# RMS norms summed by one matmul with ones, and another order of the first stage, in a transformer layer

### What is the reference?

```python
def rms_norm(x, g):
    y = x * lax.rsqrt(jnp.mean(x * x, axis=-1, keepdims=True) + EPS)
    return y * g
def swiglu(x, w1, w3, w2):
    return (jax.nn.silu(x @ w1) * (x @ w3)) @ w2

x = x + 0.5 * swiglu(rms_norm(x, ffn1_norm), ffn1_w1, ffn1_w3, ffn1_w2)   # width 2816
h = rms_norm(x, mix_norm)
c_q, c_kv, k_pe, q_s, k_s, v_s = split(h @ w_in)
y_mla = mla_attention(rms_norm(c_q, q_norm) @ w_uq, rms_norm(c_kv, kv_norm) @ w_ukv, k_pe) @ w_o_mla
y_swa = swa_attention(q_s, k_s, v_s, rel_bias, sinks) @ w_o_swa
g_mla, g_swa = split(sigmoid(h @ w_gate))
x = x + (g_mla * y_mla + g_swa * y_swa) @ w_out
x = x + 0.5 * swiglu(rms_norm(x, ffn2_norm), ffn2_w1, ffn2_w3, ffn2_w2)
return rms_norm(x, final_norm)
```

### What does the change do?

- All norms of x: `acc` starts from EPS*D/128, one f32 matmul of a 128x128 tile of ones with `acc` gives the sum in every partition, ScalarE takes exp(-0.5*ln(sum/D)) with a preloaded table, and VectorE corrects it over the full width (`newton`). The diagonal and the spread are gone.
- The kv norm goes the same way through `lat_half`. The q norm keeps its column sums, but its factor is applied in the score's exponential scale, so the q latents are split unscaled.
- First stage: x tiles lead on SyncE's queue, the first two weight units come in halves (one of them from ScalarE's queue) and are split into the space of `end_hi` and `end_lo`; both products advance together in pairs of tiles; four matmuls on zeros run ahead; VectorE adds the first norm's squares; the first norm's sum stands after the third product.
- The copies of the rotary key to the other heads move from VectorE to GpSimd.
- The final norm: one or two ones-matmuls for each half, VectorE alone makes the output tiles, and they are sent in other pieces over two queues.

```diff
-              + [("latent", 3, 0), ("root", 0, "kv"), ("latent", 3, 1), ("spread", 0, "kv"), ("latent", 4, 0),
-                 ("round", 0, "kv"), ("latent", 4, 1), ("rest", 0, "kv")] + halves("kpe", 0)
-              + [("sum", 0, "q"), ("uk", 0, 0), ("uk", 1, 0), ("root", 0, "q"), ("uk", 2, 0), ("uk", 3, 0),
-                 ("spread", 0, "q"), ("uv", 0, 0), ("round", 0, "q"), ("uv", 1, 0), ("rest", 0, "q"), ("uv", 2, 0),
+              + [("latent", 3, 0), ("root", 0, "kv"), ("rest", 2, "q"), ("latent", 3, 1), ("scale", 0, "kv"),
+                 ("latent", 4, 0), ("round", 0, "kv"), ("rest", 3, "q"), ("latent", 4, 1), ("rest", 0, "kv"),
+                 ("kpe", 0, 0), ("rest", 4, "q"), ("kpe", 0, 1), ("sum", 0, "q"), ("uk", 0, 0), ("uk", 1, 0),
+                 ("root", 0, "q"), ("uk", 2, 0), ("uk", 3, 0), ("uv", 0, 0), ("uv", 1, 0), ("uv", 2, 0),
                  ("uv", 3, 0), ("uq", 0, 0)])
     later = [("uq", h, 0) for h in range(1, MH)]
     for t in range(2 * KD - 1):
         later += halves("gate", t)
-    cost = dict(latent=12, kpe=12, sum=2, root=3, spread=6, round=0, rest=5, uk=8, uv=7, uq=10, gate=12)
+    cost = dict(latent=12, kpe=12, sum=4, root=3, scale=4, round=0, rest=2, uk=8, uv=7, uq=10, gate=12)
...
+            def first_loads():
+                def x_tiles(*tiles):
+                    for k in tiles:
+                        sp.dma_start(x[:, k, :], x_t[:, k, :]).then_inc(x_in[k], 16)
+                x_tiles(0, 1)
+                first_load(sp, 1, 0)
+                x_tiles(2, 3)
+                first_load(sp, 0, 1)
+                x_tiles(4, 5)
+                first_load(sp, 1, 1)
+                x_tiles(6, 7)
+                load(ffn1_w1[1], 2)
+                for to, of in ((one, ones), (idn, ident)):
+                    sp.dma_start(to.ap(), of).then_inc(early_in, 16)
+                load(ffn1_w3[1], 3)
+                for to, of in ((hot, onehot), (rel, rel_table)):
+                    sp.dma_start(to.ap(), of).then_inc(rel_in, 16)
+                for to, of in ((rope_sb, rope), (mask_sb, mask), (sink, sinks)):
...
-                pool.memset(acc[:, n % 2, :], 0.0).then_inc(acc_clear, 1)
+                if n == NORM_X2:
+                    pool.wait_ge(lat_scaled, 1)
+                pool.memset(acc[:, n % 2, :], EPS_PART if n in X_NORMS else 0.0).then_inc(acc_clear, 1)
...
+                elif kind == "uk":
+                    for h in range(max(2 * t, 1), 2 * t + 2):
+                        alone(kpe_ready, h + 2)
+                        pool.wait_ge(kpe_ready, 2)
+                        pool.tensor_copy(km[NOPE:P, h, :], km[NOPE:P, 0, :]).then_inc(kpe_ready, 1)
...
+            def x_norm_root(n):
+                nc.scalar.preload_act_table_set(LOG_EXP)
+                act.wait_ge(ss_ready, X_NORMS.index(n) + 1)
+                nc.scalar.activation(rms[:, :], bank[RMS_BANK][:, :], ACT.Ln, scale=1.0 / D).then_inc(x_log, 1)
+                act.wait_ge(x_log, X_NORMS.index(n) + 1)
+                nc.scalar.activation(rms[:, :], rms[:, :], ACT.Exp, scale=-0.5).then_inc(x_root, 1)
+
+            def ffn_program(u, g, fb, of, n, layer):
                 for p, nf in enumerate(PARTS):
                     def up(i):
                         up_tile(u, g, fb, 0, i)
                         up_tile(u + 2, g + 2, fb + 1, 1, i)
                     if p == 0:
 
-                        for j in range(3):
-                            split_hi(u + j + SPLIT)
+                        if u:
+                            split_hi(u + SPLIT)
+                            split_hi(u + 1 + SPLIT)
+                        x_norm_root(of)
+                        nc.scalar.preload_act_table_set("exp_and_others")
                         for j in range(2):
                             act.wait_ge(grp_read, g + 2 * j + 1)
                             nc.scalar.activation(silu[:, j, :], a_rms[:, j, :], ACT.Tanh, scale=0.5)\
                                 .then_inc(tanh_done, 1)
-                            if j == 1:
-                                split_hi(u + 3 + SPLIT)
+                            split_hi(u + 2 + j + SPLIT)
...
+            first_x_hi(0)
+            first_piece_hi(0, 0)
+            first_x_hi(1)
+            first_piece_hi(1, 0)
+            first_x_hi(2, 3)
+            first_piece_hi(0, 1)
+            first_x_hi(4, 5)
+            first_piece_hi(1, 1)
+            first_x_hi(6, 7)
             for k in range(KD):
-                act.wait_ge(x_in[k], 16)
-                scale_hi(0, k)
-                if k == 0:
-                    act.wait_ge(staged_in[0], 16)
-                    nc.scalar.activation(w_hi[:, 0, halves[1]], staged[:, 0, halves[1]], ACT.Copy).then_inc(hi_done, 1)
-                if k == 3:
-                    split_hi(1)
-                if k >= 1:
-                    square_free(NORM_X1, k - 1)
-                    square(NORM_X1, x[:, k - 1, :], k - 1)
-            square_free(NORM_X1, KD - 1)
-            square(NORM_X1, x[:, KD - 1, :], KD - 1)
-            ffn_program(0, 0, 0, NORM_MIX, 1)
+                if k == 1:
+                    split_hi(2)
+                nc.scalar.activation(first_sq[k], x[:, k, :], ACT.Square).then_inc(sq_done, 1)
+            split_hi(3)
...
+            def root_end(half):
+                r = rms[:, half_cols(half)]
+                act.wait_ge(end_summed, half + 1)
+                nc.scalar.activation(r, bank[END_SUM[half]][:, 0:HALF], ACT.Ln, scale=1.0 / D)\
+                    .then_inc(x_log, 1)
+                act.wait_ge(x_log, len(X_NORMS) + half + 1)
+                nc.scalar.activation(r, r, ACT.Exp, scale=-0.5).then_inc(end_root, 1)
...
-            def rstd_columns(n):
-
-                step = 3 * n
...
+            def newton(r, sums, half_squared, step, done, signal):
+                nc.vector.tensor_tensor(half_squared, r, r, ALU.mult).then_inc(step, 1)
+                dve.wait_ge(step, 2 * done + 1)
+                nc.vector.scalar_tensor_tensor(out=half_squared, in0=sums, scalar=-0.5 / D, in1=half_squared,
+                                               op0=ALU.mult, op1=ALU.mult).then_inc(step, 1)
+                dve.wait_ge(step, 2 * done + 2)
+                nc.vector.scalar_tensor_tensor(out=r, in0=half_squared, scalar=1.5, in1=r, op0=ALU.add, op1=ALU.mult)\
+                    .then_inc(signal, 1)
+                dve.wait_ge(signal, done + 1)
+
+            def make_rms(n):
+                m = X_NORMS.index(n)
+                dve.wait_ge(x_root, m + 1)
+                newton(rms[:, :], bank[RMS_BANK][:, :], root_sq[:, :], x_root_step, m, rms_ready)
...
+                        make_rms(n)
+                        read_a(g, 0, 0)
+                        finish_silu(fb, 0, 0)
+                        read_b(g + 1, fb, 0, 0)
+                        split_lo(u + 2 + SPLIT)
+                        read_a(g + 2, 1, 0)
+                        split_lo(u + 3 + SPLIT)
+                        finish_silu(fb + 1, 1, 0)
+                        read_b(g + 3, fb + 1, 1, 0)
...
+            first_piece_lo(0, 0)
+            scale_lo(0, 1)
+            first_piece_lo(1, 0)
+            scale_lo(0, 2)
+            scale_lo(0, 3)
+            first_piece_lo(0, 1)
+            scale_lo(0, 4)
+            scale_lo(0, 5)
+            first_piece_lo(1, 1)
+            scale_lo(0, 6)
+            scale_lo(0, 7)
+            split_lo(2)
+            dve.wait_ge(acc_clear, NORM_X1 + 1)
             for k in range(1, KD):
-                scale_lo(0, k)
-                if k == 3:
-                    split_lo(1)
+                dve.wait_ge(sq_done, k + 1)
+                if k > 1:
+                    dve.wait_ge(acc_done, k)
+                nc.vector.tensor_tensor(acc[:, 0, :], first_sq[0] if k == 1 else acc[:, 0, :], first_sq[k], ALU.add)\
+                    .then_inc(acc_done, 2 if k == 1 else 1)
+            split_lo(3)
...
+                elif kind == "sum" and part == "kv":
+                    gg = g + G_SUM["kv"]
+                    dve.wait_ge(grp_ready, gg + 1)
+                    nc.vector.tensor_scalar(lat_half[:, :], filler_bank(G_SUM["kv"])[:, :], -0.5 / KVR, -0.5 * EPS,
+                                            ALU.mult, ALU.add).then_inc(grp_read, 1)
                 elif kind == "sum":
-                    n = LATENT[part][0]
-                    variance(n, filler_bank(G_SUM[part]), grp_read)
-                elif kind == "root":
-                    rstd_columns(LATENT[part][0])
-                elif kind == "spread":
-                    n, tiles = LATENT[part]
-                    gg = g + G_SPREAD[part]
-                    dve.wait_ge(grp_ready, gg + 1)
-                    dve.wait_ge(sq_done, sq_base[n + 1])
-                    dve.wait_ge(grp_read, gg)
-                    for k in tiles:
+                    variance(NORM_Q, filler_bank(G_SUM["q"]), grp_read)
+                elif kind == "root" and part == "q":
```

(117 more changed lines are left out.)

299 lines of the change are left out of this document (116 added, 183 removed).

### What did one profiled run look like?

The page is one execution under the profiler, slowest core; times in us unless marked ns, Lnnn a source line. Parts: engine busy times, 40 slices in busy tenths (PEclk is TensorE's granted clock), DMA queues, the critical chain, the costliest instruction groups (busy, mean ns, idle before and its releaser), DMA issues.

```text
span 1144.7 us, 14986 instructions
## 1 busy us (share of the span) xinstructions
PE 1124.9 (98%) x5256; PEld 920.4 (80%) x5256; DVE 574.6 (50%) x883; ACT 398.0 (35%) x694; POOL 170.6 (15%) x136
## 2 busy tenths in 40 slices
PE   7999999999999999999999999999999999999996
PEld 5888888888888888777777788888888888888896
DVE  6644344443446436886555554445453344434544
ACT  5322222222225224684344432342231223212342
POOL 4111001100113202330000002331110011101123
PEclk9999999999999999999999999999999999999998
DMA  6234422332324231212212222232232322332222
GB/s 219 92 94 109 119 92 97 103 94 92 100 79 119 90 109 59 71 38 74 74 57 73 73 93 92 95 108 82 102 92 92 103 99 92 92 105 97 78 70 74
DMA packets 33582, 105.70 MB, mean 92 GB/s; under 512 B 3888, under 2 KB 7376, under 8 KB 33536
## 3 DMA queue, kind: packets, MB, share of 16 engines
q1 hardware_dynamic: 33104, 104.29, 27.7%
q0 software_dynamic: 192, 0.78, 0.6%
q10 hardware_dynamic: 240, 0.05, 0.0%
HBM read 102.22 MB, written 2.88 MB: 92 GB/s over the span
## 4 chain that ended last, share of the span: by engine, by line
PE 95%; DVE 2%; ACT 1%; POOL 1%; issue 0%; DMA 0%; SPq 0%; DVEq 0%; POOLq 0%; ACTq 0%
PE bank L1206 29%; PE bank L1207 29%; PE bank L1208 29%; PE bank L1326 2%; PE bank L1358 1%; PE bank L1383 1%; PE bank L1510 1%; PE bank L1512 1%; PE bank L1511 1%; PE bank L1317 1%; PE bank L1368 1%; DVE x L1182 0%; DMA x<-in_x_t 0%; PE bank L1267 0%; DVE w_lo L804 0%
## 5 line engine op out<-in xcount | busy, mean ns | idle before, releaser
L1206 PE MATMUL bank<-xg_hi,w_hi 128*128 128x512 f32 x1024 | 407.5, 398 | 8.0 <-DVE xg_lo L811 7.2
L1208 PE MATMUL bank<-xg_hi,w_lo 128*128 128x512 f32 x1024 | 400.6, 391 | 0.0
L1207 PE MATMUL bank<-xg_lo,w_hi 128*128 128x512 f32 x1024 | 400.5, 391 | 0.0
L545 ACT ACTIVATE w_hi<-staged 128x1024 fp32r<-128x1024 f32 x184 | 195.1, 1060 | 560.8 <-PE bank L1208 560.8
L804 DVE TENSOR_TENSOR w_lo<-staged,w_hi 128x1024 fp32r<-128x1024 f32 x184 | 226.9, 1233 | 99.1 <-ACT w_hi L545 98.9
L1206 PEld LDWEIGHTS bank<-xg_hi,w_hi 128*128 128x128 f32 x1024 | 193.2, 189 | 55.2 <-issue 12.3
L1208 PEld LDWEIGHTS bank<-xg_hi,w_lo 128*128 128x128 f32 x1024 | 193.2, 189 | 41.2
L1207 PEld LDWEIGHTS bank<-xg_lo,w_hi 128*128 128x128 f32 x1024 | 193.5, 189 | 39.1 <-issue 0.7
L415 POOL TENSOR_TENSOR h_lo<-hid,h_hi 128x512 f32 x44 | 70.9, 1611 | 565.3 <-ACT h_hi L568 537.0
L1206 PE MATMUL bank<-h_hi,w_hi 128*128 128x512 f32 x304 | 118.4, 389 | 0.2 <-POOL h_lo L415 0.2
L1207 PE MATMUL bank<-h_lo,w_hi 128*128 128x512 f32 x304 | 118.3, 389 | 0.0
(11 more groups left out here) (151 smaller groups left out, 1040.2 us busy)
## 6 DMA issues: line engine op xcount, KB each, us to landing
staged<-in_ffn_w SPq DMA_DIRECT2D x119, 512.0 KB, 3.3
staged<-in_w_gate SPq DMA_DIRECT2D x16, 512.0 KB, 3.2
staged<-in_w_in SPq DMA_DIRECT2D x15, 512.0 KB, 3.3
staged<-in_ffn_w SPq DMA_DIRECT2D x16, 384.0 KB, 3.1
staged<-in_w_ob SPq DMA_DIRECT2D x8, 512.0 KB, 3.2
staged<-in_w_out SPq DMA_DIRECT2D x8, 512.0 KB, 3.2
x<-in_x_t SPq DMA_DIRECT2D x8, 256.0 KB, 5.9
staged<-in_w_oa SPq DMA_DIRECT2D x4, 512.0 KB, 3.2
```

The costliest lines, as they stand in the source:

```text
L545: nc.scalar.activation(w_hi[:, u % SPLIT, :], staged[:, u % STAGED, :], ACT.Copy).then_inc(hi_done, 1)
L1206: nc.tensor.matmul(o, wh, hi, start=start, stop=False)
L1207: nc.tensor.matmul(o, wh, lo, start=False, stop=False)
L1208: return nc.tensor.matmul(o, wl, hi, start=False, stop=stop)
```

### How fast was the old version?

| | |
|---|---|
| median of 3 runs | 1145.99 us |
| the profiled execution's own time | 1146.43 us |
| its span | 1144.7 us |
| TensorE matmul busy | 1124.9 us (98%) |
| VectorE busy | 574.6 us (50%) |
| ScalarE busy | 398.0 us (35%) |
| GpSimd busy | 170.6 us (15%) |
| TensorE in the first 30 us | 22.15 us busy |
| TensorE from 1130 us on | 4.50 us busy |
| VectorE from 480 to 510 us | 26.33 us busy |

### What was expected?

The matmul engine was taken to bound the kernel, busy 1124.9 of 1144.7 us. Start 3.5, norms 4, latents wait 1.2 and end 1 summed to some 10 us off: 1136.0 us, range 1131.5 to 1140.5.

### Did it help?

Change in run time: -0.38%.

The changed kernel takes 1141.51 us (median of 8 runs, 1139.84 to 1142.67), the kernel before, beside it, 1145.95 us. The ratio is 0.9962, 95% interval [0.9953, 0.9971]: 4.4 us faster, where 10 us were forecast and 1136.0 us predicted.

The account below looks back on a forecast made before the run.

Parts of the forecast that it names:

- the end: Final norm and output: no diagonal or second spread, but wider corrections and eight tiles on VectorE; net gain about 1 us.
- the first stage: Start of the kernel: earlier full pace and denser products, less a wait for unit 4; gain about 3.5 us.
- the attention stage: Attention stage: kv and q norms get cheaper and the wait on scaled latents goes; no loss in the sum.
- The failed step: First stage, after the fourth product: TensorE waits for VectorE's low part of unit 4, about 3 us.
- four warm-up matmuls and the denser stream: Start of the kernel: these should bring TensorE's fast pace at 10 to 11 us.
- 1.2 us wait: TensorE's wait on the scaled latents should go, as q no longer waits for its scale; 1.2 us.
- the rival that would make the whole kernel slower: Attention stage: table loads on near-full VectorE, longer kv chain stalls TensorE, unit 4 later still; 1149 us, chance of slower 0.03.
- The rival's other half: Attention stage: ScalarE's table loads fall there; part of the 1149 us case, no size of its own, chance of slower 0.03.
- The norms: Norms outside the first: one full f32 matmul replaces one-column records and spread, q loses its spread; gain about 4 us.
- The strongest way to the other side: Attention stage: table loads, longer kv chain stalling TensorE, unit 4 later still; time 1149 us, chance of slower 0.03.

Follow-up runs that it names:

- the two mends: Changed kernel with unit 4 split ahead of the first norm and without the kv norm's three full-width correction operations: 1135.16 us together.
- the first alone: Changed kernel with unit 4 split before the first norm's logarithm and correction instead of behind the first tanh: 1136.87 us.

### Why was the prediction wrong?

The kernel became 4.4 us faster (1145.95 to 1141.51 us). The main cause is the end: with the new final norm and output alone in the old kernel it took 1142.25 us instead of 1145.26, 3.0 of the 4.4 us (interval 1.8 to 4.0). All the rest, a denser first stage and cheaper norms, nets only about 1.4 us, because two new waits of TensorE, 2.6 us in the first stage and 1.8 us in the attention stage, and the low clock behind them took back most of it: with the split of unit 4 (the weights of the fifth product) moved ahead of the first norm the kernel took 1136.87 us, with the kv norm's correction left out 1137.88 us, with both 1135.16 us. That the time landed only 1 us outside the range is luck in part: the end gave 2 us more than forecast, while the first stage and the attention stage together fell short by some 7 us.

- **The first stage was put at 3.5 us, and its times were right up to the last step.** The first product matmul came at 7.27 us, not at 6. The forecast had the first two products done at 19.5 us (19.9 in the trace), the fourth done at 31.5 us (31.7) and TensorE waiting until 34.5 us for unit 4 (34.86). The failed step is what followed: the wait was priced at its own length. Behind it TensorE's mean granted clock was 0.55 from 35.0 to 38.8 us, it started a matmul every 0.43 us instead of every 0.23, and the product took 7.16 us for 5.45. So 3.1 us ahead became 1.4 us ahead. Moving unit 4's split forward made the kernel 4.6 us faster, of which the traces show 3.0 in this stage. The Trainium skill, TensorE: Matmul & The Clock Gate, section on what is actually happening, describes the array as running at either 1.2 or 2.4 GHz according to its recent activity; the trace agrees, with 0.43 and 0.23 us a matmul. One reason that was given failed: full pace was to come from four warm-up matmuls and the denser stream. Without the four it came at 11.0 us and not at 11.5, and the kernel took 1140.52 us. The row of the kernel before was also read too simply: up to 14.4 us its matmuls came in threes, 1.7 to 2.2 us from one group to the next, each waiting for a low part from VectorE, so there the clock was not what held it up.
- **The step that failed most: the attention stage was counted as pure gain.** The kv and q norms' saving (1.7 us by the starts of the records) and the end of a 1.2 us wait were to give 2.9 us. The stage lost 2.3 us (442.28 against 439.58 us at its first transposed tile, 649.13 against 648.73 at its last). The kv norm's three full-width corrections and two scalings were put into VectorE's queue ahead of a small reciprocal that the softmax waits for; TensorE waited 1.8 us, where it had waited 0.2, and then ran at a mean granted clock of 0.61 from 473.0 to 476.5 us, which cost another 1.6. That VectorE was nearly full in this stage (26.33 of 30 us busy from 480 us on) was seen, and was put into the rival that would make the whole kernel slower, not into the sum. Without the three corrections the kernel was 3.6 us faster. The rival's other half, table loads of ScalarE in the attention steps, cost nothing that can be seen: the one load within the stage stands at 539.25 us, and TensorE runs on without a wait behind it.
- **The 1.2 us wait was replaced.** The q latents no longer wait for their scale, as forecast, but a latent product then waited 1.7 us for ScalarE's reading of a bank. With the key's copies back on VectorE that wait was 1.0 us, and the kernel took 1139.58 us (1138.74 to 1141.47, which overlaps the changed kernel's 1139.84 to 1142.67). That the copies on GpSimd are why ScalarE read late is thus likely and not shown.
- **The norms were sized a little too high.** In the kernel before, eight one-column records take TensorE 0.81 us (456.60 to 457.41) and the spread 0.86 (467.20 to 468.06); the ones-matmul takes about 0.86 too. A norm of x or of kv saves 0.81 and the q norm 0.86, so the four outside the first come to 3.3 us, not 4. The forecast read busy time, in which records overlap, where the distance between starts was the price.
- **The end was put at 1 us and gave 3.0.** This is the term that was mis-sized to the other side. The larger part of it lies in the norm: from the last product's read to the first output tile it was 3.90 us instead of 5.67. And where the forecast charged VectorE for making eight tiles instead of six, it made the eight alone in 2.77 us, where the six had taken 3.16 beside GpSimd's two. The Trainium skill, SBUF — State Buffer, section on the two separate sides, says that VectorE, in an instruction with two operands in SBUF, and GpSimd share a pair of ports which one instruction holds to its end while the other engine is blocked. These times fit it, and so does a 0.69 us correction that took 1.67 us and ended just behind a GpSimd addition.
- **The range, 1131.5 to 1140.5 us, ended too low.** Its upper bound left 4.5 us for gains that fail; the low clock behind the first wait (1.7 us) and the second wait with its low clock (3.4 us), neither of them in the sum, are 5.1 us. The strongest way to the other side that the prediction named, a longer kv chain that stalls TensorE, did happen in part; it took much of the gain and did not turn it.
- **Open:** the two mends gave 6.4 us together and 8.2 us one by one. The traces put them at 3.0 and 3.4 us, so the excess is in the 4.6 us of the first alone, most likely because its unprofiled runs kept full pace behind the 1.8 us wait, which no trace shows. Open is also how much of the first stage's gain is the execution and how much the change; the first stage alone in the old kernel was not tried.

### What carries over to other kernels?

Price a wait of some two microseconds on a busy TensorE at its own length and up to as much again for the half pace behind it: 2.6 us cost 4.3 here, and 1.8 us cost 3.4. When work on a row of four columns is turned into work over the full width, look at what stands behind it in that engine's queue, not at the engine's busy share. In a tail, count the engines that touch the same stretch together: here one engine with eight tiles (2.77 us) beat two with six and two (3.16 us).

### What did the runs show of the hardware?

- The low clock behind a wait is not certain. The wait of 1.81 us at 471 us was followed by a mean granted clock of 0.61 over 3.5 us in the changed kernel; with the rotary key's copies back on VectorE the wait was 1.81 us again, and this execution kept one matmul every 0.23 us.
- The same first stage reached full pace at 18.4 us in one execution and at 14.2 us in another, 1.8 us apart by the time of the first norm's sums (25.23 and 23.44 us). The granted clock's column has 1.00 from 7 to 18 us in both, where matmuls were 0.43 us apart; the spacing has to be read instead.
- Four matmuls on zeros, 3.7 us of TensorE (1.2 to 4.9 us) and then 2.4 us of waiting ahead of the product, did not bring lasting full pace sooner: 10.7 to 12.9 us in five executions with them, 11.0 in one without.
- A VectorE operation on four columns, 0.16 us by itself, took 1.26 us while GpSimd was in a full-width addition of 1.58 us.
